# Four whole rows per partition: a new layout of the down weights in a streamed mixture of experts

## The chip, the core and the metric

The kernel runs on one NeuronCore of a Trainium2 chip. The metric is the device time of one execution in microseconds; the time shown is the median of three runs. Everything is in fp32.

## The reference

The program is a trunk of two layers over 256 tokens of width 1024. Each layer has a token mixer (differential attention in the first, a Conformer convolution in the second) and then a mixture of 32 experts, of which each token uses two of one group of eight. What matters here is the expert:

```python
for e in range(N_EXPERTS):
    hid = jax.nn.silu(t @ w_gate[e]) * (t @ w_up[e])
    y = y + combine[:, e:e + 1] * (hid @ w_down[e])
```

`w_gate[e]` and `w_up[e]` have 1024 rows of 512, `w_down[e]` has 512 rows of 1024: 2 MB each, 6 MB an expert, and 402 MB for the 64 experts of the two layers.

## The kernel before

The program is written engine by engine, with semaphores between them. All large weights pass through a **ring** of nine buffers of 2 MB (`ring`, 128 partitions x 4096 numbers). SyncE issues the loads in a fixed order by `load` (line 257): it waits until the piece that was in the slot nine places before has been used (`piece_used`), then starts the DMA (line 262). In an expert layer `load_moe` (line 278) issues gate of expert e + 1, down of expert e, up of expert e + 1, and so on, 96 pieces a layer.

Gate and up come by `up_src` (line 272): partition p takes the eight whole rows 8p to 8p + 7, one run of 16 KB. Down comes by `down_src` (line 275): partition p takes the rows p, 128 + p, 256 + p and 384 + p, four runs of 4 KB.

TensorE works through the same pieces in `step` (line 673). For one expert, at most 64 tokens (`SLOTS`) have been collected as columns of `xw`. `up` (line 624) multiplies them with a gate or up piece: for each of eight row groups c, two matmuls of 256 columns (line 632), one for each half `hf` of the 512 hidden columns. The halves use the 64 columns of the array and the 64 partitions of `psum` that belong to them. So a piece is 16 matmuls; the trace shows two records for each matmul. VectorE multiplies the silu of the gate with up (`hid`), `turn_hidden` (line 636) transposes the result in two blocks of 128 columns, and ScalarE copies it out as `hidT` (line 987 copies the product of down, line 980 `hidT`). `down` (line 651) multiplies `hidT` with the down piece: four groups f of 128 hidden units, two halves of 512 output columns (line 660). After each second expert, `combine` (line 665) spreads the weighted rows over the tokens (line 671).

The hidden unit that a partition p of group f stands for must be the same on both sides: column 128 f + p of gate and up, and row 128 f + p of down, before the change.

Two VectorE lines are spoken of beside this: line 1044 in `normalise` (it reads a row of `x` and writes it into `h` with a step of 128 numbers), and lines 1186 and 1247, which work on contiguous rows.

Of the kernel before, what the change touches and what calls it, by code (L numbers as in the profile page):

```python
# [16 lines left out]
P = 128  # L17
# [3 lines left out]
KC = D // P  # L21
# [10 lines left out]
FC = F // P  # L32
SLOTS = 64
# [14 lines left out]
RING = 9  # L48
# [36 lines left out]
def build(nc, x_in, consts_in, p, out):  # L85
# [7 lines left out]
    with ctx:  # L93
        def sb(name, shape, dt=fp32):
            return ctx.enter_context(nc.sbuf_tensor(name, shape, dt))
# [5 lines left out]
        ring = [sb(f"ring{i}", [P, 4096]) for i in range(RING)]  # L101
# [11 lines left out]
        psum = ctx.enter_context(nc.psum_tensor("psum", [P, 8, BANK], fp32))  # L113
# [59 lines left out]
        st, at = {}, 0  # L173
# [77 lines left out]
        def both_bank(e):  # L251
            return 4 if e % 2 == 0 else 7
# [3 lines left out]
        def _(sp):  # L256
# [16 lines left out]
                return w[l, bass.ds(e, 1)].rearrange("o (p c) f -> p (o c f)", c=KC)  # L273

            def down_src(l, e):
                return p["moe_w_down"][l, bass.ds(e, 1)].rearrange("o (c p) f -> p (o c) f", p=P)

            def load_moe(l):
                base = MOE_BASE[l]
                load(base, up_src(p["moe_w_gate"], l, 0))  # L280
                load(base + 1, up_src(p["moe_w_up"], l, 0))
                with sp.Fori(0, 5) as i:
                    for k in range(6):
                        at = base + 2 + 3 * k
                        load(18 * i + at, up_src(p["moe_w_gate"], l, 6 * i + k + 1), at % RING)
                        load(18 * i + at + 1, down_src(l, 6 * i + k), (at + 1) % RING)
                        load(18 * i + at + 2, up_src(p["moe_w_up"], l, 6 * i + k + 1), (at + 2) % RING)
                at = base + 92
                load(at, up_src(p["moe_w_gate"], l, EXPERTS - 1))
                load(at + 1, down_src(l, EXPERTS - 2))  # L290
                load(at + 2, up_src(p["moe_w_up"], l, EXPERTS - 1))
                load(at + 3, down_src(l, EXPERTS - 1))
# [6 lines left out]
            w = p["diff_w_in"][0]  # L299
# [14 lines left out]
            for l in range(2):  # L314
# [4 lines left out]
                for g in range(GROUPS):  # L319
                    at = GROUPS + g * PER_GROUP  # L320
# [17 lines left out]
        def has_arrived(eng, place, slot=None, lap=0):  # L338

            eng.wait_ge(arrived[place % RING], 16 * (place // RING + lap + 1))  # L340
# [3 lines left out]
        def _(pe):  # L344
# [215 lines left out]
            def experts(l):  # L560
# [17 lines left out]
                for t in range(NT):  # L578
                    all_turned(2 * l + 1, t)
                    for c in range(KC):  # L580
                        mm = pe.matmul(psum[0:CHOICES, 4 + 2 * t, 0:P], router_w[:, l, c, :],  # L581
                                       hT[:, c, t * P:(t + 1) * P], start=(c == 0), stop=(c == KC - 1))
                    mm.then_inc(m["logits"], 1)
                for t in range(NT):
                    pe.wait_ge(m["logits_out"], t + 1)
                    mm = pe.transpose(psum[:, 5, 64 * t:64 * t + CHOICES],
                                      logits_T[:, t * P:(t + 1) * P], ident[0:CHOICES, 0:CHOICES])
# [11 lines left out]
                for t in range(NT):  # L599
                    at = psum[:, 6, 64 + 32 * t:96 + 32 * t]  # L600
# [4 lines left out]
                    mm = pe.matmul(at, before, picked[:, t, :], start=False, stop=True)  # L605
                mm.then_inc(m["pos"], 1)

                for at, counted in ((0, picked), (32, cum)):
                    pe.matmul(psum[:, 4, at:at + 32], ones, counted[:, 0, :], start=True, stop=False)
                    mm = pe.matmul(psum[:, 4, at:at + 32], ones, counted[:, 1, :], start=False, stop=True)  # L610
# [12 lines left out]
                def up(place, lap, rows_in, bank, col, between=None):  # L623


                    has_arrived(pe, place, lap=lap)
                    w = ring[place % RING][:].rearrange("q (c f) -> q c f", c=KC)
                    for c in range(KC):
                        if c == KC // 2 and between:
                            between()  # L630
                        for hf in range(2):
                            mm = pe.matmul(psum[hf * SLOTS:(hf + 1) * SLOTS, bank, col:col + 256], rows_in[:, c, :],  # L632
                                           w[:, c, hf * 256:(hf + 1) * 256], start=(c == 0), stop=(c == KC - 1))
                    mm.then_inc(piece_used, 1)

                def turn_hidden(e):
# [40 lines left out]
                def step(i, k):  # L677

                    e, at, lap = 6 * i + (k + 1), base + 2 + 3 * k, 2 * i
                    rows_in, bank = moe["xw"][:, (k + 1) % 2], both_bank(k + 1)  # L680
                    pe.wait_ge(m["xw"], e)
                    up(at, lap, rows_in, bank, 0, lambda: turn_hidden(e - 1))
                    down(e - 1, k % 2 == 1, at + 1, lap)
                    if k % 2 == 1:
                        turn_combine(3 * i + k // 2)
                    up(at + 2, lap, rows_in, bank, 256)
                    if k % 2 == 1:
                        combine(3 * i + k // 2)
# [7 lines left out]
                pe.wait_ge(m["xg_dve"], 4)  # L696
                pe.wait_ge(m["flag"], 1)
                up(base, 0, first_in, both_bank(0), 0)
                pe.wait_ge(m["sel"], 2)
                for k in range(KC, KC + 4):  # L700
# [8 lines left out]
                e, at = EXPERTS - 1, base + 92  # L709
                rows_in, bank = moe["xw"][:, e % 2], both_bank(e)  # L710
# [12 lines left out]
                with pe.If(late > SLOTS):  # L723
                    with pe.Fori(0, EXPERTS) as e:
                        pe.wait_ge(m["ov_added"], 4 * e + 1)
                        for f in range(FC):
                            pe.wait_ge(m["ov_loaded"], 48 * (FC * e + f + 1))
                            for bank, wt in ((4, "wg"), (5, "wu")):
                                for c in range(KC):
                                    mm = pe.matmul(psum[:, bank, 0:T], ovf[wt][:, c, :], hT[:, c, :], start=(c == 0),  # L730
                                                   stop=(c == KC - 1))
                            mm.then_inc(m["ov_gu"], 1)
                            pe.wait_ge(m["ov_hid"], FC * e + f + 1)
                            for t in range(NT):
                                for n in range(2):
                                    mm = pe.matmul(psum[:, 2 * t + n, :], ovf["hid"][:, t * P:(t + 1) * P],
                                                   ovf["wd"][:, n * 512:(n + 1) * 512], start=(f == 0),
                                                   stop=(f == FC - 1))
# [828 lines left out]
```

## Time and profile before

| what | value |
|---|---|
| median of 3 runs | 1308.28 us (1302.1 to 1308.81) |
| the profiled execution | 1306.92 us, span 1305.2 us |
| TensorE busy | 1188.3 us, 91% |
| DMA moved | 436.30 MB, mean 334 GB/s over the span |
| chain that ended last | PE 21%, DMA 18%, DVE 3%, ACT 1% |
| granted TensorE clock, mean | 0.979 |

A page of the profile shows one execution. Busy time is time in which an engine has an instruction at work; for TensorE records overlap and their ends are modelled. In the slices, each digit is a fortieth of the span, 32.6 us. A wait is put down to what came last before the engine went on.

### The profile page before, as it was taken

How to read it: one execution, taken by the hardware profiler on the slowest of the kernel's cores; microseconds unless marked ns; L12 is line 12 of the kernel's file. 1: busy time of each engine (PE TensorE's matmuls, PEld its weight loads, DVE VectorE, ACT ScalarE, POOL GpSimd, SP SyncE). 2: the span in 40 equal slices, each digit the busy share in tenths (PEclk: the TensorE clock that was granted, in tenths of full speed). 3: DMA queues.
4: the chain of work that ended last, by engine and by line, in shares of the span. 5: the costliest groups of instructions: out<-in, count | busy, mean ns of one | idle time of the engine just before them, and what ended most of it. 6: DMA issues, size and time to landing. Idle time of an engine off the chain costs nothing. (4 is left out here: it accounts for less than half of the span.)

```text
span 1305.2 us, 17208 instructions
## 1 busy us (share of the span) xinstructions
PE 1188.3 (91%) x6903; PEld 641.9 (49%) x6903; DVE 323.1 (25%) x803; ACT 277.4 (21%) x658; POOL 51.5 (4%) x42
## 2 busy tenths in 40 slices
PE   6998989999999999898899479999999998889897
PEld 3455465555544444444478354655555544444443
DVE  3364352110111000110149983511011100100101
ACT  2166321111111111111214363211111111111111
POOL 0000001000000000000005350000000000000000
PEclk9998989999999999999999679999999999999999
DMA  9791117999999999999995202379999999999995
GB/s 336 240 382 71 65 65 266 426 421 423 420 421 423 424 423 421 419 423 424 405 410 221 85 1 70 123 284 421 419 423 423 421 424 418 421 424 423 422 421 218
DMA packets 78613, 436.30 MB, mean 334 GB/s; under 512 B 16040, under 2 KB 16336, under 8 KB 62192
## 3 DMA queue, kind: packets, MB, share of 16 engines
q1 hardware_dynamic: 78160, 435.13, 81.9%
q0 software_dynamic: 416, 0.68, 0.2%
q8 instruction: 24, 0.39, 0.1%
q14 instruction: 13, 0.11, 0.0%
HBM read 434.74 MB, written 1.05 MB: 334 GB/s over the span
## 5 line engine op out<-in xcount | busy, mean ns | idle before, releaser
L632 PE MATMUL psum<-ring,scratch 128*64 128x256 f32 x4096 | 479.6, 383 | 37.5 <-DMA ring<-in_moe_w_gate 18.5
L632 PEld LDWEIGHTS psum<-ring,scratch 128*64 128x64 f32 x4096 | 283.6, 137 | 228.3 <-issue 75.6
L660 PE MATMUL psum<-ring,h 128*64 128x512 f32 x1024 | 231.5, 594 | 14.8 <-DMA ring<-in_moe_w_down 14.3
L1395 DVE TENSOR_TENSOR scratch<-scratch,psum 128x256 f32<-128x256 f32 x64 | 27.0, 422 | 556.7 <-ACT scratch L976 556.7
L987 ACT ACTIVATE h<-psum 64x512 f32<-64x512 f32 x128 | 75.8, 592 | 332.5 <-PE psum L660 330.9
L660 PEld LDWEIGHTS psum<-ring,h 128*64 128x64 f32 x1024 | 72.8, 137 | 138.0 <-issue 129.9
L671 PE MATMUL psum<-h 128*128 128x512 f32 x256 | 118.4, 605 | 2.8 <-ACT h L987 2.8
L452 PE MATMUL psum<-ring,hT 128*128 128x512 f32 x192 | 86.7, 603 | 1.6 <-DMA ring<-in_diff_w_in 1.6
L1211 DVE SCALAR_TENSOR_TENSOR scratch<-scratch 128x256 f32<-128x256 f32 x141 | 87.5, 685 | 1.1
L980 ACT ACTIVATE h<-psum 128x256 f32<-128x256 f32 x64 | 24.6, 384 | 246.7 <-PE psum L640 246.7
L671 PEld LDWEIGHTS psum<-h 128*128 128x128 f32 x256 | 46.0, 189 | 61.9 <-issue 61.9
L1499 POOL TENSOR_TENSOR h<-h 128x512 f32<-128x512 f32 (+1 forms) x30 | 45.5, 1517 | 507.8 <-ACT h L905 504.8
L976 ACT ACTIVATE scratch<-psum 128x256 f32<-128x256 f32 x64 | 24.6, 385 | 179.1 <-PE psum L632 179.1
L1399 DVE COPY h<-psum 128x256 f32<-128x256 f32 x32 | 13.6, 424 | 194.6 <-PE psum L647 194.6
L509 PE MATMUL psum<-hT,ring 128*128 128x256 f32 x256 | 57.0, 387 | 0.0
L452 PEld LDWEIGHTS psum<-ring,hT 128*128 128x128 f32 x192 | 36.1, 194 | 42.4 <-issue 42.3
L509 PEld LDWEIGHTS psum<-hT,ring 128*128 128x128 f32 x256 | 49.8, 195 | 7.0
L534 PE MATMUL psum<-scratch 128*128 128x256 f32 x82 | 24.8, 464 | 14.9 <-DVE scratch L1194 10.4
L1391 DVE COPY scratch<-scratch 128x512 f32 x64 | 27.4, 428 | 29.7 <-issue 27.7
L472 PE MATMUL psum<-ring,scratch 128*128 128x512 f32 x64 | 30.9, 628 | 1.0 <-ACT scratch L821 0.8
L619 PE MATMUL psum<-scratch,h 128*128 128x384 f32 (+1 forms) x128 | 29.9, 388 | 0.0
L534 PEld LDWEIGHTS psum<-scratch 128*128 128x128 f32 x82 | 18.5, 235 | 21.6 <-DVE scratch L1194 11.1
(186 smaller groups left out, 671.8 us busy)
## 6 DMA issues: line engine op xcount, KB each, us to landing
ring<-in_moe_w_gate SPq DMA_DIRECT2D x64, 2048.0 KB, 29.9
ring<-in_moe_w_up SPq DMA_DIRECT2D x64, 2048.0 KB, 35.2
ring<-in_moe_w_down SPq DMA_DIRECT2D x64, 2048.0 KB, 33.6
ring<-in_diff_w_in SPq DMA_DIRECT2D x6, 2048.0 KB, 19.5
ring<-in_conv_w_in SPq DMA_DIRECT2D x4, 2048.0 KB, 24.2
ring<-in_diff_w_out SPq DMA_DIRECT2D x2, 2048.0 KB, 17.6
ring<-in_conv_w_out SPq DMA_DIRECT2D x2, 2048.0 KB, 20.2
x<-in_x SPq DMA_DIRECT2D x2, 512.0 KB, 4.3
```

Of the source, the lines that this page charges most:

```text
L452: mm = pe.matmul(psum[:, n % 2, :], hT[:, c, (n % 2) * P:(n % 2 + 1) * P], w[:, c, :], start=(c == 0), stop=(c == KC - 1))
L472: mm = pe.matmul(psum[:, 2 * t + n, :], att["qk"][:, t, (4 * half + c) * P:(4 * half + c + 1) * P], w[:, c, n * 512:(n + 1) * 512], start= ...
L509: mm = pe.matmul(psum[:, bank, jj * T:(jj + 1) * T], w[:, c, j * P:(j + 1) * P], hT[:, c, :], start=(c == 0), stop=(c == KC - 1))
L534: pe.matmul(psum[:, j % 2, 0:T], conv["diag"][:, n % 4, :], conv["u"][:, j, tap:tap + T], start=(tap == 0), stop=((j, tap + 1) not in PE_T ...
L619: mm = pe.matmul(bank, h[:, t, c, :], moe["sel"][:, t, at:end], start=(t == 0), stop=(t == NT - 1))
L632: mm = pe.matmul(psum[hf * SLOTS:(hf + 1) * SLOTS, bank, col:col + 256], rows_in[:, c, :], w[:, c, hf * 256:(hf + 1) * 256], start=(c == 0 ...
L660: mm = pe.matmul(psum[hf * SLOTS:(hf + 1) * SLOTS, 5, :], moe["hidT"][:, f % 2, (f // 2) * SLOTS:(f // 2 + 1) * SLOTS], w[:, f, hf * 512:( ...
L671: mm = pe.matmul(psum[:, 2 * hf + t, :], moe["combT"][:, t * P:(t + 1) * P], moe["outs"][:, hf * 512:(hf + 1) * 512], start=False, stop=la ...
L987: nc.scalar.activation(moe["outs"][odd * SLOTS:(odd + 1) * SLOTS, hf * 512:(hf + 1) * 512], psum[hf * SLOTS:(hf + 1) * SLOTS, 5, :], ACT.C ...
L1211: ins = V.scalar_tensor_tensor(out=conv["cv"][:, j, :], in0=src, scalar=weight, in1=conv["cv"][:, j, :], op0=ALU.mult, op1=ALU.add)
L1391: V.tensor_copy(moe["xw"][:, buf], moe["xg"][:, :, bass.ds(begin, SLOTS)]).then_inc(m["xw"], 1)
L1499: nc.gpsimd.tensor_tensor(conv["acc"][:, both, :], conv["acc"][:, both, :], conv["prod"][:, n % 3, both, :], ALU.add).then_inc(C["pool_ste ...
```

## The change

Down weights are loaded with four whole rows for each partition: partition p takes the rows 4p to 4p + 3, one run of 16 KB. So hidden unit 4p + f now belongs to partition p of group f, and the gate and up matmuls take the columns 4p + f in that order: 128 columns with a step of four for f = 0 and 1 (first half) or 2 and 3 (second half). The number of matmuls, their shapes and what follows them stay.

```diff
             def down_src(l, e):
-                return p["moe_w_down"][l, bass.ds(e, 1)].rearrange("o (c p) f -> p (o c) f", p=P)
+                return p["moe_w_down"][l, bass.ds(e, 1)].rearrange("o (p c) f -> p (o c f)", c=FC)
...
-                    w = ring[place % RING][:].rearrange("q (c f) -> q c f", c=KC)
+                    w = ring[place % RING][:].rearrange("q (c p f) -> q c f p", c=KC, f=FC)
                     for c in range(KC):
                         if c == KC // 2 and between:
                             between()
                         for hf in range(2):
-                            mm = pe.matmul(psum[hf * SLOTS:(hf + 1) * SLOTS, bank, col:col + 256], rows_in[:, c, :],
-                                           w[:, c, hf * 256:(hf + 1) * 256], start=(c == 0), stop=(c == KC - 1))
+                            at = psum[hf * SLOTS:(hf + 1) * SLOTS, bank, col:col + 256]
+                            mm = pe.matmul(at.rearrange("q (a b) -> q a b", a=2), rows_in[:, c, :],
+                                           w[:, c, 2 * hf:2 * hf + 2, :], start=(c == 0), stop=(c == KC - 1))
                     mm.then_inc(piece_used, 1)
```

On SyncE, inside the loop of `load_moe` of the first layer, the load of a down piece stands between a gate and an up piece (the last column is partitions x elements):

```order
 L262 DMA ring<-in_moe_w_gate 128x4096
 L261 REGISTER_ALU
-L262 DMA ring<-in_moe_w_down 128x4x1024
+L262 DMA ring<-in_moe_w_down 128x4096
 L261 REGISTER_ALU
 L262 DMA ring<-in_moe_w_up 128x4096
```

The place in the queue is the same; the load has one run for each partition instead of four, like its neighbours. On TensorE no row moves: the matmuls of line 632 stand at line 633 of the changed file.

## Rows read from the trace of the kernel before

**Rows 1.** The page, part 2: TensorE, DMA and GB/s in 40 slices.

```profile
PE   6998989999999999898899479999999998889897
DMA  9791117999999999999995202379999999999995
GB/s 336 240 382 71 65 65 266 426 421 423 420 421 423 424 423 421 419 423 424 405 410 221 85 1 70 123 284 421 419 423 423 421 424 418 421 424 423 422 421 218
```

**Rows 2.** Busy time by stretches of the two expert layers; the first line names the columns.

```profile
core 0: us, PE busy (x) PEld busy (x) DVE busy (x) ACT busy (x) POOL busy (x), PEclk, DMA share, GB/s
...
350.00:400.00 50.00, 50.00 (x342) 25.64 (x340) 5.76 (x14) 7.81 (x16) 0.00 (x0) 1.00 1.01 424
400.00:450.00 50.00, 45.35 (x305) 22.55 (x302) 5.34 (x13) 7.42 (x15) 0.00 (x0) 1.00 1.01 419
...
900.00:950.00 50.00, 50.00 (x336) 25.27 (x334) 5.76 (x14) 7.81 (x16) 0.00 (x0) 1.00 1.02 422
...
1100.00:1150.00 50.00, 43.84 (x292) 21.25 (x290) 4.92 (x12) 7.18 (x15) 0.00 (x0) 1.00 1.01 423
```

**Rows 3.** TensorE's waits (us, times, longest): 838 to 1300 us, then 205 to 640.

```profile
PE psum L632 <- DMA ring<-in_moe_w_gate: 9.3, 7, 1.4
PE psum L660 <- DMA ring<-in_moe_w_down: 6.7, 8, 0.9
PE psum L632 <- DMA ring<-in_moe_w_up: 6.3, 8, 0.8
...
PE psum L632 <- DMA ring<-in_moe_w_gate: 9.2, 7, 1.3
PE psum L660 <- DMA ring<-in_moe_w_down: 7.1, 8, 0.9
```

**Rows 4.** The page, part 2: the DMA packets by size.

```profile
DMA packets 78613, 436.30 MB, mean 334 GB/s; under 512 B 16040, under 2 KB 16336, under 8 KB 62192
```

**Rows 5.** Short stretches: two of down packets alone, then three of gate and up.

```profile
463.50:466.50 3.00, 1.68 (x16) 1.26 (x16) 1.61 (x4) 0.38 (x1) 0.00 (x0) 1.00 1.00 400
478.50:481.50 3.00, 3.00 (x9) 1.44 (x8) 0.85 (x2) 0.39 (x1) 0.00 (x0) 1.00 1.00 403
...
455.00:462.00 7.00, 6.94 (x50) 3.21 (x46) 0.00 (x0) 1.25 (x3) 0.00 (x0) 1.00 1.00 426
469.00:476.00 7.00, 5.30 (x30) 2.07 (x30) 0.42 (x1) 1.18 (x2) 0.00 (x0) 1.00 1.02 434
484.00:491.00 7.00, 6.95 (x48) 3.20 (x48) 0.00 (x0) 1.52 (x3) 0.00 (x0) 1.00 1.00 424
```

**Rows 6.** SyncE's timeline (start, us): second and third down load of each layer.

```profile
114.02 0.38 SPq L262 DMA_DIRECT2D ring<-in_moe_w_down  x1
...
195.94 0.38 SPq L262 DMA_DIRECT2D ring<-in_moe_w_down  x1
...
719.52 0.38 SPq L262 DMA_DIRECT2D ring<-in_moe_w_down  x1
...
841.73 0.38 SPq L262 DMA_DIRECT2D ring<-in_moe_w_down  x1
```

**Rows 7.** The chain that ended last (start, us): an up piece, a combine.

```profile
876.84 3.60 PE psum L632 x32
880.45 3.63 PE psum L671 x8
```

**Rows 8.** The page, part 5: the gate and up matmuls of both layers.

```profile
L632 PE MATMUL psum<-ring,scratch 128*64 128x256 f32 x4096 | 479.6, 383 | 37.5 <-DMA ring<-in_moe_w_gate 18.5
```

**Rows 9.** VectorE's groups by line and shape: a stepped one, two contiguous ones.

```profile
L1044 DVE TENSOR_SCALAR h<-x,stat 128x1024 f32<-128x1024 f32 x8 | 10.8, 1344 | 0.3
...
L1186 DVE TENSOR_TENSOR x<-x,scratch 128x1024 f32<-128x1024 f32 x2 | 2.4, 1222 | 0.0
...
L1247 DVE TENSOR_TENSOR scratch<-scratch 128x256 f32<-128x256 f32 x8 | 2.8, 420 | 0.0
```

## The prediction

> **What bounds the kernel now.** I read the 40 slices first, then stretches of the two expert layers, then what TensorE waits for there. The slices show two long plateaus in which the DMA engines are full and move some 422 GB/s, with TensorE nearly full beside them [rows 1]. Between them lie the attention's end and the convolution, where the DMA engines idle; nothing of this change is there. In the plateaus the stretches split in two halves: from 350 to 400 us and from 900 to 950 us TensorE is busy all the time although the DMA engines are full as well; from 400 to 450 us and from 1100 to 1150 us TensorE is at 91 and 88% while the rate is still 419 and 423 GB/s [rows 2]. So an expert layer starts bound by TensorE, which eats the pieces that the ring held, and ends bound by the weight stream.
>
> The waits say how close the two are. In the second layer (838 to 1300 us) TensorE waits for gate, down and up pieces 9.3 + 6.7 + 6.3 = 22.3 us, and in the first (205 to 640 us) about the same, with 9.2 us for gate and 7.1 us for down [rows 3]. That is the whole gain that faster loads can give, some 22 us a layer, and it is also the whole cover that a slower TensorE has.
>
> **What the change removes: three packets of every four in a down load.** The page counts 78613 packets, of which 62192 are under 8 KB [rows 4]; the difference, 16421, is the 64 gate and 64 up pieces with one 16 KB packet for each of 128 partitions (16384) and a few more. A down piece has 128 x 4 rows of 4 KB. After the change it has the shape of a gate piece, 128 x 4096 in one run. What that is worth shows inside the stream, where the three kinds follow one another: in stretches that hold packets of down alone the DMA engines, busy all the time, move 400 to 403 GB/s, and in stretches of gate and up 424 to 434, mean 428 [rows 5]. A piece is 2.097 MB, so 2.097/0.4015 = 5.22 us for a down piece and 2.097/0.428 = 4.90 us for a gate piece: 0.32 us less. The plateau as a whole gives less: three pieces, 6.291 MB at 422 GB/s, are 14.91 us, and three at 4.90 us are 14.70, 0.21 us less per expert. I take 0.26 us, between the two, because the short stretches have some of their neighbours in them, and keep 0.21 and 0.32 for the range.
>
> How many of the 64 down loads count? A load that is issued into an idle stream is early in any case. In each layer the first two are issued while the stream idles (the second of them at 114.0 and 719.5 us), the third at 195.9 and 841.7 us, just where the plateau begins [rows 6]. So 30 a layer: 60 x 0.26 = 15.6 us (12.6 to 19.2). It all comes out of waits: 7.8 us a layer is taken from 22.3, so TensorE still waits 14.5 us a layer for the stream, and the end of each layer moves by the whole amount. What is late next is still the stream. SyncE issues the same loads in the same order, so no queue is passed; that issuing a down load may take less time than before is worth nothing, as SyncE waits for a free slot or for room in the queue.
>
> The Trainium skill has a rule on this term ("DMA: Bandwidth & Descriptors", Why small descriptors are slow): about three cycles are added to each packet's 32-byte beats. By it, an estimate, a 4 KB packet has 131 cycles, four have 524 and one of 16 KB has 515, which is 1.7% of 4.90 us or 0.09 us a down load and 5 us in all. The stretches show 6%, and they decide.
>
> **What it adds: a stride under the moving operand.** Gate and up matmuls (line 632) still have 256 columns each, but take them with a step of four fp32 numbers, 16 bytes, instead of one. No instruction is added or moved. Their pace now: 32 records, two for each matmul, with the two 64-wide halves side by side, take 3.60 us, so a pair of 256 columns takes 225 ns, 0.88 ns a column; the full-width combine, eight records of 512 columns in 3.63 us, has the same 0.88 to 0.89 [rows 7]. In all, line 632 is busy 479.6 us, 239.8 us a layer [rows 8]. So each per cent that the stride costs is 2.4 us a layer, on the path wherever TensorE is the bound, and in the rest until the waits are used up. Two thresholds follow: up to 14.5/239.8 = 6% the gain on the loads stays whole, and at 22.3/239.8 = 9.3% the change is worth nothing.
>
> The trace before has no TensorE operand with such a step, so the price is bounded by the nearest row: VectorE's line 1044 walks 1024 numbers with a step of 512 bytes on its output side. It takes 1344 ns. The contiguous line 1186 takes 1222 ns for as many, and line 1247 420 ns for 256, which is 1.044 ns a number and 153 ns fixed; line 1044 is then (1344 - 153)/1024 = 1.16 ns a number [rows 9]. A jump with every number costs VectorE 10 to 11%, far from double. Below, the end is zero: a stride can't make reading faster. Above, if 1.16 ns is the least time for a new place in SBUF for any engine, TensorE's 0.88 ns becomes 1.16, 32% more; with the fixed part counted in, 1344/1024 = 1.31 ns, 49% more. I take zero. TensorE reads a number only every 0.88 ns, not much faster than VectorE's 1.04, and VectorE nearly keeps its pace with a jump at every number. The row is on the writing side and of another engine, so this is the weakest step of the forecast.
>
> The sum against the profiled run: 1306.92 - 15.6 = 1291.3 us. The median of the three runs is 1.4 us above the profiled one, so 1292.7 us in its terms; I say **1292.5 us**.
>
> **Rivals.** (1) TensorE pays for every column, and becomes the bound. This ends on the slow side and has one place, line 632 in both layers. Its price is 239.8 us x the extra share, less the 22.3 us of waits that hide it, twice. With VectorE's price for a new place, 32%: (76.7 - 22.3) x 2 = +109 us, 1417 us; with 49%: (117.5 - 22.3) x 2 = +190 us, 1499 us. It decides from 9.3% on. For it: the step is new for TensorE, and its two halves now jump at every column at once in the same partitions. Against it: line 1044 at 10 to 11%, where the price per jump is below what would hurt much.
>
> (2) TensorE reads half as fast: +100% is (239.8 - 22.3) x 2 = +435 us, 1743 us. The two halves each fetch a new place per column, and if one had to wait for the other, a pair would take 450 ns and not 225. No row shows such a thing; the two halves of a down matmul run side by side at full pace now, but from contiguous rows. The Trainium skill speaks for this rival or the one before ("SBUF — State Buffer", in the part on the DMA port swizzle; likewise "Advanced Engine Details and Errata", SBUF Cachelines): SBUF is read in lines of 16 bytes, two hits on a line are wanted to hide an access, and an operand that takes a new line each time pays. A step of four fp32 numbers is one hit a line. The 10% of line 1044 does not look like half speed, but that line is VectorE's.
>
> (3) A small price, 6 to 11%, that eats the gain. At VectorE's own 10%: (24.0 - 22.3) x 2 = +3 us, 1312 us in the median's terms. Or the down loads gain nothing, because the 400 GB/s in the short stretches comes from the row where the stream turns from one tensor to the next: then 1308 us. Against the second: the pure stretches of 3 us lie inside the piece and repeat.
>
> **How the numbers follow.** The stride is free and the loads gain: 0.52, with 1285 to 1299 us (19.2 and 12.6 us of gain, and the 3 us or so by which the runs before differ). A small price or no gain: 0.12, 1300 to 1316 us. A price per jump (1): 0.18, 1317 to 1500 us. Half speed (2): 0.18, about 1743 us. 0.5% is about what a measurement of this kernel can tell from no change, 6.5 us, so 1301.7 and 1314.8 us are the borders: faster 0.53, same 0.11, slower 0.36. The range that leaves out no more than 2 in 10 must take in (1) and leaves out (2): 1285 to 1500 us.
>
> **What would show it.** In the profile after: the packets under 8 KB fall by 64 x 512 = 32768 and those above rise by 8192; the plateaus go from about 422 to about 428 GB/s; stretches of down packets are no slower than the others. Line 633, the old 632, keeps 3.60 us for 32 records and 479 us in all: this is the step that decides. TensorE's waits for pieces fall from 22 to about 14.5 us a layer. If instead line 633 takes 4.7 us or 7.2 us for 32 records, the waits for DMA vanish, the DMA rate falls in the plateaus and the time is that of rival (1) or (2). The forecast is wrong, too, if the waits fall by much less than 7.8 us a layer while line 633 is unchanged: then the loads were not priced rightly.

## The result: a third slower, and bound by TensorE through both expert layers

The changed kernel takes **1730.13 us** (median of 6 runs, 1728.69 to 1734.01) against 1306.78 us before (6 runs): ratio 1.325, 95% interval 1.322 to 1.328. The forecast was 1292.5 us with a range up to 1500; the time is that of rival (2), half speed, which was priced at 1743 us.

The page of the changed kernel, parts 1 and 2, beside [rows 1] and [rows 4]:

```profile
span 1729.3 us, 17208 instructions
...
PE 1656.7 (96%) x6903; PEld 663.3 (38%) x6903; DVE 323.0 (19%) x803; ACT 277.2 (16%) x658; POOL 51.1 (3%) x42
...
PE   7988999999999999999996699999999999999997
...
DMA  9832277777788888878822022777788888778840
GB/s 339 284 154 98 98 291 308 291 291 298 308 313 312 312 305 312 310 296 300 330 99 98 1 97 98 292 291 298 310 314 311 313 305 311 310 293 304 314 158 25
DMA packets 54037, 436.30 MB, mean 252 GB/s; under 512 B 16040, under 2 KB 16336, under 8 KB 29424
```

The packets under 8 KB have fallen by 32768, as the new runs of 16 KB must make them. But the plateaus of the stream, once 422 GB/s, are mostly at 290 to 314: the DMA engines now wait for TensorE. (SyncE's loads wait 1062 us in all for line 633 to free a slot of the ring; for line 632 they waited 543 us.) Two of the stretches of [rows 2], again with TensorE first and the DMA share and GB/s last:

```profile
350.00:400.00 50.00, 50.00 (x216) 16.92 (x214) 2.88 (x7) 5.30 (x11) 0.00 (x0) 1.00 0.83 325
1100.00:1150.00 50.00, 50.00 (x218) 16.88 (x216) 3.31 (x8) 5.09 (x10) 0.00 (x0) 1.00 0.79 302
```

TensorE is busy without a gap in both, at the full granted clock (1.00), and in the first it gets through 216 records where it got through 342 [rows 2]. The groups by line and shape say which records are slow. The gate and up matmuls and the down matmuls before the change, then after it:

```profile
L632 PE MATMUL psum<-ring,scratch 128*64 128x256 f32 x4096 | 479.6, 383 | 37.5 <-DMA ring<-in_moe_w_gate 18.5 <-DMA ring<-in_moe_w_up 12.6 <-DVE scratch L1391 4.2
L660 PE MATMUL psum<-ring,h 128*64 128x512 f32 x1024 | 231.5, 594 | 14.8 <-DMA ring<-in_moe_w_down 14.3 <-issue 0.5
...
L633 PE MATMUL psum<-ring,scratch 128*64 128x256 f32 x4096 | 957.8, 632 | 5.5 <-DVE scratch L1392 4.2 <-ACT scratch L994 1.3
L661 PE MATMUL psum<-ring,h 128*64 128x512 f32 x1024 | 231.5, 594 | 1.0 <-issue 1.0
```

Line 633, the old 632, is busy 957.8 us instead of 479.6: twice as long. The down matmuls of line 661, which still read in a row, keep the 231.5 us of before. No wait for a ring piece is left in either group. And in the chain that ended last a piece now reads

```profile
1103.19 3.44 PE psum L661 x16
1106.63 0.37 PE psum L648 x2
1107.00 7.42 PE psum L633 x29
1114.41 3.63 PE psum L672 x8
```

7.4 us for an up piece where [rows 7] has 3.60, and 3.63 for the combine as before. The account closes: TensorE is busy 1656.7 - 1188.3 = 468.4 us longer, its waits for ring pieces before, 18.5 + 12.6 + 14.3 = 45.4 us over both layers, are gone, and 468.4 - 45.4 = 423.0 us; the span grew by 1729.3 - 1305.2 = 424.1. (Line 633 alone grew by 478.2 us, which is more than 468.4; the busy times of TensorE's groups overlap, so they don't add up to its own.)

### The profile page after: what moved, and what is told of

Same layout as the page of the kernel before. It is cut to its first block and busy times, and to the rows that moved or that the text cites. A ratio compares the mean times of both kernels' runs of the same rounds, so it can differ in the third digit from the quotient of the medians.

```text
span 1729.3 us, 17208 instructions
## 1 busy us (share of the span) xinstructions
PE 1656.7 (96%) x6903; PEld 663.3 (38%) x6903; DVE 323.0 (19%) x803; ACT 277.2 (16%) x658; POOL 51.1 (3%) x42
## 5 line engine op out<-in xcount | busy, mean ns | idle before, releaser
L633 PE MATMUL psum<-ring,scratch 128*64 128x256 f32 x4096 | 957.8, 632 | 5.5 <-DVE scratch L1392 4.2
L633 PEld LDWEIGHTS psum<-ring,scratch 128*64 128x64 f32 x4096 | 307.2, 151 | 571.7 <-issue 570.1
L661 PE MATMUL psum<-ring,h 128*64 128x512 f32 x1024 | 231.5, 594 | 1.0 <-issue 1.0
L641 PEld LDWEIGHTS psum<-con,scratch 128*128 128x128 f32 x128 | 12.8, 140 | 54.5 <-issue 52.9
## 6 DMA issues: line engine op xcount, KB each, us to landing
ring<-in_conv_w_in SPq DMA_DIRECT2D x4, 2048.0 KB, 10.5
```

Of the source, the lines that this page charges most:

```text
L633: mm = pe.matmul(at.rearrange("q (a b) -> q a b", a=2), rows_in[:, c, :], w[:, c, 2 * hf:2 * hf + 2, :], start=(c == 0), stop=(c == KC - 1))
L641: mm = pe.transpose(psum[:, 6, j * P:(j + 1) * P], moe["hid"][:, j * P:(j + 1) * P], ident)
L661: mm = pe.matmul(psum[hf * SLOTS:(hf + 1) * SLOTS, 5, :], moe["hidT"][:, f % 2, (f // 2) * SLOTS:(f // 2 + 1) * SLOTS], w[:, f, hf * 512:( ...
```

## The experiments

**1. The new loads alone.** Gate and up stay as before.

```diff
-                return p["moe_w_down"][l, bass.ds(e, 1)].rearrange("o (c p) f -> p (o c) f", p=P)
+                return p["moe_w_down"][l, bass.ds(e, 1)].rearrange("o (p c) f -> p (o c f)", c=FC)
```

> The new down loads alone; gate and up are read in a row as before, so hidden units and down rows are paired wrongly and that part of the sum is not the reference's. If the step under the moving operand is the whole cost, line 632 stays at 479.6 us in all and the time falls by what the loads were priced at: 15.6 us (12.6 to 19.2), to about 1291 us, with 14.5 us of waits for pieces left a layer. If the new loads themselves harm the stream or TensorE's reading, the time stays at 1307 us or rises.

Measured: 1294.06 us against 1305.58, ratio 0.992, 95% interval 0.989 to 0.995. So the loads do what they are for, and a little less than priced: 11.5 us. Stretches of this run, to be laid beside [rows 2]:

```profile
350.00:400.00 50.00, 50.00 (x338) 25.44 (x336) 5.76 (x14) 7.38 (x16) 0.00 (x0) 1.00 1.01 428
...
900.00:950.00 50.00, 50.00 (x339) 25.30 (x339) 5.34 (x13) 7.42 (x15) 0.00 (x0) 1.00 1.01 428
1100.00:1150.00 50.00, 45.73 (x299) 22.54 (x297) 4.58 (x11) 6.23 (x13) 0.00 (x0) 1.00 1.01 429
```

The stream runs at 428 to 429 GB/s instead of 422 to 424. TensorE's waits for pieces (us in total, times, longest) are

```profile
PE psum L632 <- DMA ring<-in_moe_w_gate: 15.7, 12, 1.3
...
PE psum L632 <- DMA ring<-in_moe_w_up: 11.1, 14, 0.8
...
PE psum L660 <- DMA ring<-in_moe_w_down: 9.7, 14, 0.7
```

36.5 us in all where there were 45.4. None of the loss comes from the loads.

**2. The step alone.** The changed kernel with the down loads of before (the line of experiment 1 turned back).

> The step of four alone; down is loaded as before, so hidden units and down rows are paired wrongly and that part of the sum is not the reference's. If the step is the whole cost: line 633 busy 957 us in all and about 1730 us, the loads being hidden behind TensorE either way. If the loads have a part in the loss: clearly below 1730 us.

Measured: 1733.32 us, one run, and line 633 busy as long as in the changed kernel:

```profile
L633 PE MATMUL psum<-ring,scratch 128*64 128x256 f32 x4096 | 957.9, 632 | 5.4 <-DVE scratch L1392 4.2 <-ACT scratch L994 1.2
```

The step is the whole cost.

**3. Do the two halves collide?** In the changed kernel both halves of a matmul pair take numbers of the same 16 bytes at about the same time: columns 4q and 4q + 1 here, 4q + 2 and 4q + 3 there. This run sets them four row groups apart:

```diff
                         for hf in range(2):
...
+                            ch = (c + 4 * hf) % KC
-                            mm = pe.matmul(at.rearrange("q (a b) -> q a b", a=2), rows_in[:, c, :],
-                                           w[:, c, 2 * hf:2 * hf + 2, :], start=(c == 0), stop=(c == KC - 1))
+                            mm = pe.matmul(at.rearrange("q (a b) -> q a b", a=2), rows_in[:, ch, :],
+                                           w[:, ch, 2 * hf:2 * hf + 2, :], start=(c == 0), stop=(c == KC - 1))
```

> The changed kernel, but the second half goes through the eight row groups four places later than the first, so that the two halves side by side no longer take numbers of the same 16 bytes at the same time but of places 8 KB apart. Theory A (each reading stream by itself is at half pace when every number lies 16 bytes on): unchanged, about 1730 us and 957 us in line 633. Theory B (two streams that fetch the same place at the same moment stand in each other's way): line 633 falls well below 957 us, at best to 480 us, and the time towards 1292 us.

Measured: 1729.25 us, one run. The line (634 here) is unchanged:

```profile
L634 PE MATMUL psum<-ring,scratch 128*64 128x256 f32 x4096 | 957.9, 632 | 5.5 <-DVE scratch L1393 4.2 <-ACT scratch L995 1.3
```

A collision on one place is not the cause. This run can't rule out that any two streams at once disturb each other; the next one does.

**4. One stream, many steps.** The kernel before with a tail behind the last expert, in which TensorE reads the resident tile `hT` (2048 numbers in each partition) full width, one stream at a time, 24 matmuls or 48 records a row. Cut to its core, without the loops that issue each matmul 24 times; the matmuls stand in the lines 761, 763, 765, 767, 769, 771, 773 and 775, in this order:

```diff
+            flat = hT[:].rearrange("q c t -> q (c t)")
...
+            def stepped(s, n=256, first=0):
+                return flat[:, 0:n * s].rearrange("q (n s) -> q s n", s=s)[:, first, :]
+            def runs(s, run, n):
+                return flat[:, 0:n * s].rearrange("q (n s) -> q n s", s=s)[:, :, 0:run]
...
+                pe.matmul(whole, ones, stepped(1), start=True, stop=True)
...
+                pe.matmul(whole, ones, stepped(2), start=True, stop=True)
...
+                pe.matmul(whole, ones, stepped(3), start=True, stop=True)
...
+                pe.matmul(whole, ones, stepped(4), start=True, stop=True)
...
+                pe.matmul(whole, ones, stepped(8), start=True, stop=True)
...
+                pe.matmul(two(2), ones, runs(4, 2, 128), start=True, stop=True)
...
+                pe.matmul(two(2), ones, runs(8, 2, 128), start=True, stop=True)
...
+                pe.matmul(two(4), ones, runs(8, 4, 64), start=True, stop=True)
```

> The kernel before with a tail behind the last expert: ten rows of 24 full-width matmuls of 256 columns (48 records each) that read a resident tile with different steps, one stream at a time, and then a few VectorE and ScalarE copies of 512 numbers with and without a step. Its output is as before and its time is longer by the tail. A matmul record of 256 columns should take about 0.22 us in a row. Theory A (one stream alone pays, by how many numbers it finds in 16 bytes): step 2 as step 1, 0.22 us; step 4 and 8 0.45 us; step 3 between or equal to one of them; pairs of neighbours with a jump of 16 or 32 bytes 0.22 us. Theory B (it takes two streams at once): all of them 0.22 us. For VectorE, if line 1044 spoke only for writing: a copy that reads with step 4 takes longer than one that writes with step 4, up to double; if VectorE has no such price: all alike, 0.65 us or so.

Measured: 1433.88 us in all, one run, against 1305.58 without the tail. Its groups by line and shape (after the bar: busy us of 48 records, mean ns of one):

```profile
L769 PE MATMUL psum<-hT,con 128*128 128x256 f32 x48 | 22.3, 639 | 0.0
L767 PE MATMUL psum<-hT,con 128*128 128x256 f32 x48 | 21.9, 632 | 0.0
L765 PE MATMUL psum<-hT,con 128*128 128x256 f32 x48 | 16.5, 508 | 0.0
...
L773 PE MATMUL psum<-hT,con 128*128 128x256 f32 x48 | 11.1, 391 | 0.0
L771 PE MATMUL psum<-hT,con 128*128 128x256 f32 x48 | 11.1, 388 | 0.0
L763 PE MATMUL psum<-hT,con 128*128 128x256 f32 x48 | 11.0, 388 | 0.0
...
L761 PE MATMUL psum<-hT,con 128*128 128x256 f32 x48 | 10.5, 379 | 0.0
L775 PE MATMUL psum<-hT,con 128*128 128x256 f32 x48 | 10.5, 379 | 0.0
```

While the row with step 4 runs, the granted clock is 1.00 and the DMA engines are idle (the last three columns), so neither a lower clock nor the weight stream has a part in this:

```profile
1332.00:1350.00 18.00, 18.00 (x41) 8.23 (x41) 0.00 (x0) 0.00 (x0) 0.00 (x0) 1.00 0.00 0
```

Theory A holds: one stream alone pays, and by how many numbers it finds in 16 bytes. With step 4, 21.9 us / 48 / 256 is 1.78 ns for each new line of 16 bytes. That one number gives the other rows. Step 8 has as many lines and takes 2% more. Step 3 has 192 lines in 256 numbers: 192 x 1.78 = 342 ns a record, and 16.5/48 is 344. Step 2 and pairs of neighbours have 128 lines, 228 ns, and 11.0 to 11.1 us/48 is 230. In a row, or in fours, a record takes 219 ns (10.5/48), 0.85 ns a number, and the 64 lines (114 ns at 1.78 ns each) hide in it. The stepped matmuls of the changed kernel agree: 957.8 us / 2048 pairs is 468 ns for two halves of 256 lines side by side, against 456 ns for the single stream. So each half has its own stream and pays its own lines. The Trainium skill ("SBUF — State Buffer", Door 1: The DMA port swizzle) has the rule that an operand wants two hits on each 16-byte line; by these rows the trace agrees, with 5% left at two hits (step 2) and double the time at one (step 4).

The tail also had a few instructions of the other engines over 512 numbers:

```profile
L1064 ACT ACTIVATE h<-hT 128x512 f32<-128x512 f32 x2 | 2.1, 1105 | 0.0
L1062 ACT ACTIVATE scratch<-hT 128x512 f32<-128x512 f32 x2 | 1.2, 622 | 139.0 <-PE psum L779 139.0
L1520 DVE TENSOR_SCALAR scratch<-hT 128x512 f32<-128x512 f32 x2 | 1.1, 616 | 0.0
...
L1523 DVE TENSOR_SCALAR scratch<-hT 128x512 f32<-128x512 f32 x2 | 1.1, 622 | 0.0
L1515 DVE TENSOR_SCALAR scratch<-hT 128x512 f32<-128x512 f32 x2 | 0.8, 424 | 133.2 <-PE psum L779 133.2
L1517 DVE TENSOR_SCALAR scratch<-hT 128x512 f32<-128x512 f32 x2 | 0.8, 421 | 0.0
```

ScalarE reads with step 4 in 1105 ns (line 1064) and in a row in 622 (1062). VectorE takes 424 ns in a row (1515), 421 with step 2 (1517), 616 reading with step 4 (1520) and 622 writing with step 4 (1523). So VectorE pays too, less, and alike on both sides.

**5. Why did line 1044 show no price?** A short tail on the kernel before, with the kinds of VectorE instruction that [rows 9] compared; the three shown are lines 1489, 1491 and 1494.

```diff
+            by = st["rstd"][:, 0:1]
...
+                V.tensor_scalar(scratch[:, 512 * k:512 * k + 512], flat[:, 0:512], by, None, ALU.mult)
...
+                V.tensor_scalar(scratch[:, 512 * k:512 * k + 512],
+                                flat.rearrange("q (n s) -> q s n", s=4)[:, k, :], by, None, ALU.mult)
...
+                V.tensor_tensor(scratch[:, 512 * k:512 * k + 512], flat[:, 0:512], flat[:, 512:1024], ALU.add)
```

A last pair (line 1496) takes both sources of the addition with step 4, and ScalarE's lines 1029, 1031, 1034 and 1037 copy in a row, read with step 2, write with step 3 and write with step 4.

> The kernel before with a short tail behind the last expert: ScalarE and VectorE instructions over 512 numbers with and without a step of four, here with a scalar for each partition or two sources. It asks why line 1044 showed no price. Theory A (VectorE has time for a new line with every number when it works at one number in 1.04 ns, its pace with a scalar for each partition or two sources): 0.65 to 0.7 us with and without the step. Theory B (reading costs VectorE double, and line 1044 only wrote with a step): 0.7 us in a row and over 1 us with the step. ScalarE, which took 0.62 us in a row and 1.1 us reading with step 4: step 2 about 0.62; writing with a step of 3 or 4 either 0.62 (only reading costs) or about 1.1.

Measured, by line and shape:

```profile
L1496 DVE TENSOR_TENSOR scratch<-hT 128x512 f32<-128x512 f32 x2 | 2.0, 1057 | 0.0
L1037 ACT ACTIVATE scratch<-hT 128x512 f32<-128x512 f32 x2 | 2.0, 1088 | 0.0
L1034 ACT ACTIVATE scratch<-hT 128x512 f32<-128x512 f32 x2 | 1.6, 855 | 0.0
...
L1494 DVE TENSOR_TENSOR scratch<-hT 128x512 f32<-128x512 f32 x2 | 1.3, 683 | 0.0
L1491 DVE TENSOR_SCALAR scratch<-hT,stat 128x512 f32<-128x512 f32 x2 | 1.2, 665 | 0.0
L1031 ACT ACTIVATE h<-hT 128x512 f32<-128x512 f32 x2 | 1.2, 642 | 0.0
...
L1029 ACT ACTIVATE h<-hT 128x512 f32<-128x512 f32 x2 | 1.1, 621 | 4.3 <-PE psum L747 4.3
L1489 DVE TENSOR_SCALAR scratch<-hT,stat 128x512 f32<-128x512 f32 x2 | 0.9, 482 | 4.0 <-ACT scratch L1037 4.0
```

Neither theory fits as written. The instruction of line 1044's kind, one source and a scalar for each partition, takes 482 ns in a row and 665 with step 4, so it does pay, 38%. Line 1044 itself fits the stepped pace: its 1344 ns for 1024 numbers [rows 9] are about twice 665 for 512. The addition of two sources takes 683 ns in a row already and 1057 with both stepped. Lines 1186 and 1247, which served as the contiguous measure, have two sources as well: such instructions run at the slower pace by themselves, and that hid the price in the comparison. ScalarE pays for writing as for reading: 855 ns at step 3 and 1088 at step 4 against 621; reading with step 2 it takes 642.

**6. Two numbers a line: the same loads, with pairs.** If a second number on the line pays for it, the long runs can be had without the loss. Each half takes two neighbouring columns of every four, and the transposes of `hid` (two of 128 columns an expert) put them in order:

```diff
-                            mm = pe.matmul(psum[hf * SLOTS:(hf + 1) * SLOTS, bank, col:col + 256], rows_in[:, c, :],
-                                           w[:, c, hf * 256:(hf + 1) * 256], start=(c == 0), stop=(c == KC - 1))
+                            at = psum[hf * SLOTS:(hf + 1) * SLOTS, bank, col:col + 256]
+                            mm = pe.matmul(at.rearrange("q (p a) -> q p a", a=2), rows_in[:, c, :],
+                                           w[:, c, :, 2 * hf:2 * hf + 2], start=(c == 0), stop=(c == KC - 1))
...
-                        mm = pe.transpose(psum[:, 6, j * P:(j + 1) * P], moe["hid"][:, j * P:(j + 1) * P], ident)
+                        mm = pe.transpose(psum[:, 6, j * P:(j + 1) * P],
+                                          moe["hid"].rearrange("q (p a) -> q a p", a=2)[:, j, :], ident)
```

with `w` viewed as `"q (c p f) -> q c p f"` and the down loads of experiment 1.

> Down in runs of four rows as in the changed kernel, but each half takes two neighbouring columns of every four (4q and 4q + 1, or 4q + 2 and 4q + 3), 128 pairs with a jump of 16 bytes from pair to pair; the transposes of the hidden rows take every second column to put them in order. If what costs is a new 16-byte line for each number, and two numbers a line pay for it as in the tail of the run before (11.1 us for 48 records against 10.5): gate and up 480 x 11.1/10.5 = 507 us in all, 14 us more a layer, which the 18 us of waits that the loads alone left still cover: 1292 to 1297 us. If the two halves side by side must share those lines, gate and up are nearer 957 us and the time is above 1400 us.

Measured: 1295.32 us against 1305.11, ratio 0.990, 95% interval 0.988 to 0.993.

```profile
L633 PE MATMUL psum<-ring,scratch 128*64 128x256 f32 x4096 | 500.5, 392 | 17.9 <-DMA ring<-in_moe_w_up 6.3 <-DMA ring<-in_moe_w_gate 6.1 <-DVE scratch L1393 4.2
L662 PE MATMUL psum<-ring,h 128*64 128x512 f32 x1024 | 230.9, 593 | 4.7 <-DMA ring<-in_moe_w_down 3.7 <-issue 1.0
...
L641 PE MATMUL psum<-con,scratch 128*128 128x128 f32 x128 | 32.3, 335 | 1.1 <-DVE scratch L1397 1.1
L641 PEld LDWEIGHTS psum<-con,scratch 128*128 128x128 f32 x128 | 20.0, 205 | 27.1 <-issue 25.5
```

Gate and up take 500.5 us, 21 more than with the loads alone (479.3), the transposes (line 641) 32.3 instead of 28.0, and the waits for pieces have shrunk from 36.5 us to 6.3 + 6.1 + 3.7 = 16.1. So the waits have paid for 20 of these 26 us. Its median is within 1.3 us of that of the loads alone, while the profiled run, the longest of the six, is 5 us above (1296.8 against 1291.4 us of span). This version is 1% faster than the kernel before and takes a quarter less time than the changed one.

**7. Shorter runs, TensorE in a row.** Down in two runs of two rows for each partition (8 KB), gate and up untouched, and the same transposes with step 2:

```diff
-                return p["moe_w_down"][l, bass.ds(e, 1)].rearrange("o (c p) f -> p (o c) f", p=P)
+                return p["moe_w_down"][l, bass.ds(e, 1)].rearrange("o (b p c) f -> p (o b) (c f)", b=2, c=2)
```

> Gate and up in a row as before. Down comes in two runs of two rows for each partition (8 KB), and only the transposes of the hidden rows take every second column. Line 632 stays at 480 us, the transposes at 28 us (step 2 costs a twentieth at most). If the stream's gain goes with the length of a run, two thirds to all of the 11.5 us that runs of 16 KB gave alone: 1294 to 1299 us. If runs of 8 KB move no faster than those of 4 KB: 1305 us.

Measured: 1295.04 us against 1305.11, ratio 0.993, 95% interval 0.990 to 0.996, with the stream at 426 GB/s from 300 to 400 us. The expectation missed the transposes: they take 32.5 us and not 28, as in experiment 6. The intervals of 6 and 7 overlap, so which is better is open; this one leaves 36.7 us of waits for pieces, that is, room.

## Why the prediction was wrong

The **bound** was read rightly: TensorE bound at first, the stream after that, some 22 us of waits a layer. With it the thresholds nearly held. Up to 6% on gate and up the gain was to stay whole, and experiment 6 paid 4.4% (500.5 against 479.3) and kept it within 1.3 us by the medians; double was to cost (239.8 - 22.3) x 2 = 435 us, and the profiled run shows 424.

The **loads** had the right mechanism and were priced too high: 15.6 us (12.6 to 19.2) against 11.5 measured alone (7 to 14 us by the interval). The term that was too large is the 0.26 us per down load: 11.5/60 is 0.19 us, if 60 loads count as I took it. The plateau's 0.21 us, the low end, gives 12.6 and lies within the interval; the 0.32 us of the short stretches of [rows 5], which I let pull the value up, does not. The waits missed as well: they were to fall to 14.5 us a layer and fell to 18.2 (36.5/2), with line 632 unchanged at 479.3 us. The span of the profiled run fell by 13.8 us (1305.2 to 1291.4), but these waits by 8.9 only; where the rest went stays open. Plateaus at 428 GB/s and the count of packets came as forecast. The 5 us estimated from the packet rule of the Trainium skill ("DMA: Bandwidth & Descriptors", Why small descriptors are slow) lie below the interval, and the measurement decides.

The step that **failed** is the price of the stride: "I take zero." It rested on line 1044 as the nearest row, with 10 to 11%, and experiments 4 and 5 show two faults in that. The row was compared with an instruction of another kind, slow in itself; against its own kind a step of four costs VectorE 38%. And the engines differ: a new line of 16 bytes takes TensorE 1.78 ns in each stream, twice its 0.85 ns a number (10.5 us/48/256), while a stepped VectorE copy takes 616 to 665 ns for 512 numbers, at most 1.3 ns each. So the bounds that I drew from VectorE, 32 and 49%, were no bounds for TensorE.

**Rivals.** (2) is what happened, at 1730 where it said 1743, but not by the way it gave first: the halves don't wait for each other (experiments 3 and 4), each stream is at half pace by itself. That its first reason gives the same doubling is luck. The rule of the Trainium skill ("SBUF — State Buffer", Door 1: The DMA port swizzle) that stood beside it was the better evidence; it spoke for (1) and (2), and I gave them 0.18 each. (1) had the right place and too low a price. (3), a load gain that vanishes, fell with experiment 1. The range, up to 1500 us, left this case out by choice.

## What to carry to other kernels

A moving operand of TensorE should find at least two fp32 numbers in each 16 bytes: price a stepped one at 1.78 ns for each new line, each stream by itself, against 0.85 ns a number, and take the larger; here that came within 2% for one stream and within 7% for two halves side by side. A reordering that a DMA layout asks for can be moved to where it costs little, here partly into pairs of neighbours (21 us more in gate and up) and partly into small transposes (4.3 us more). And a nearest row bounds an unknown price only if it is of the same engine and is compared with its own kind in a row.

## What the runs showed that was not expected

The stationary operand is dearer with a step as well. In the tail of experiment 4 these lines (777 with step 4, 779 in a row) load 128 columns each:

```profile
L777 PEld LDWEIGHTS psum<-con,hT 128*128 128x128 f32 x48 | 11.3, 328 | 0.0
...
L779 PEld LDWEIGHTS psum<-con,hT 128*128 128x128 f32 x48 | 9.1, 190 | 1.2
```

328 ns against 190, of which the matmuls beside them hide most: 11.4 us for the 48 of line 777, 10.5 for those of 779. And here two numbers in 16 bytes are not enough: in the transposes of experiments 6 and 7 the hidden rows are the stationary operand, and with step 2 their loads take 205 ns (line 641 in experiment 6) instead of 140, and the transposes are 4.3 us longer in all. ScalarE's price, 1105 ns against 622 for 512 numbers, is (1105 - 622)/512 = 0.94 ns more for each number, near TensorE's 0.93 (1.78 - 0.85), on a different engine with a different pace; no run shows whether that is more than chance.
